# Sample rows' short convolution, silu and norm moved into the recurrence's ninth tile, with the sample stage's loads reordered

**Profiler page.** How to read it: one execution, slowest core, us unless ns; L and a number is a source line. 1 busy time by engine, 2 the same in 40 slices (tenths; PEclk the granted TensorE clock), 3 DMA queues, 4 the chain that set the end, 5 groups by cost and what they waited for, 6 DMA issues and landing times. The chain is left out here.

```text
span 2126.7 us, 23555 instructions
## 1 busy us (share of the span) xinstructions
PE 1631.9 (77%) x8809; PEld 818.7 (38%) x8809; DVE 1277.5 (60%) x2217; ACT 440.6 (21%) x1178; POOL 685.5 (32%) x571
## 2 busy tenths in 40 slices
PE   3699978897989955767675167888984499999980
PEld 2344334232323302656565134445542233333330
DVE  3999889888888854767764553566755111111117
ACT  2200000000000014545452012333330011111111
POOL 1146546554555632242431000000001243434413
PEclk9799965998989956888887567999996699999995
DMA  8688999999999994011100642010000899999857
GB/s 299 212 292 307 417 418 411 421 421 421 419 422 422 421 402 178 22 48 32 31 17 21 194 164 101 35 42 33 25 35 33 359 354 397 409 422 393 320 155 276
DMA packets 132104, 521.04 MB, mean 245 GB/s; under 512 B 27500, under 2 KB 49324, under 8 KB 88191
## 3 DMA queue, kind: packets, MB, share of 16 engines
q0 software_dynamic: 63792, 416.02, 48.6%
q1 hardware_dynamic: 67942, 103.46, 14.2%
q10 hardware_dynamic: 256, 0.07, 0.0%
HBM read 551.46 MB, written 52.89 MB: 284 GB/s over the span
## 5 line engine op out<-in xcount | busy, mean ns | idle before, releaser
L477 DVE TENSOR_TENSOR ram<-ram 128x2048 f32<-128x2048 f32 x128 | 293.1, 2290 | 74.9 <-DMA ram<-in_cache_k,pd_pages 71.5
L574 PE MATMUL ps<-ram 128*128 128x512 f32 (+1 forms) x768 | 311.3, 559 | 0.0
L484 DVE TENSOR_REDUCE ram<-ram 128x32 f32<-128x2048 f32 x128 | 291.5, 2278 | 0.0
L340 POOL DMA_INDIRECT ram<-in_cache_k,pd_pages x128 | 166.5, 1301 | 306.9 <-DVE ram L484 282.2
L347 POOL DMA_INDIRECT ram<-in_cache_v,pd_pages x128 | 209.8, 1639 | 102.9 <-PE ps L586 47.6
L586 PE MATMUL ps<-ram 128*32 128x512 f32 x1024 | 168.7, 751 | 95.6 <-DMA ram<-in_cache_v,pd_pages 88.4
L574 PEld LDWEIGHTS ps<-ram 128*128 128x128 f32 x768 | 149.0, 217 | 174.9 <-issue 174.9
L572 PE MATMUL ps<-ram 128*128 128x512 f32 x384 | 178.7, 620 | 0.0
L1725 POOL DMA_DIRECT2D scr_hn<-am_hn x9 | 6.1, 676 | 473.7 <-DVE am_hn L1856 473.7
L2329 PE MATMUL ps<-arena,ex_xT 128*64 128x512 f32 x704 | 155.9, 596 | 0.0
L399 ACT ACTIVATE ram<-ps 128x512 f32<-128x512 f32 (+1 forms) x75 | 41.0, 546 | 548.1 <-PE ps L574 332.7
(11 more groups left out here) (396 smaller groups left out, 2453.9 us busy)
## 6 DMA issues: line engine op xcount, KB each, us to landing
scr_ys<-ex_y SPq DMA_DIRECT2D x64, 256.0 KB, 7.2
ram<-in_w_in SPq DMA_DIRECT2D x7, 2048.0 KB, 20.7
scr_proj<-ram SPq DMA_DIRECT2D x39, 256.0 KB, 7.0
scr_projT<-ram SPq DMA_DIRECT2D x27, 256.0 KB, 8.3
ram<-scr_projT SPq DMA_DIRECT2D x8, 786.0 KB, 5.1
ram<-in_x SPq DMA_DIRECT2D x9, 512.0 KB, 4.3
x<-scr_proj SPq DMA_DIRECT2D x1, 4608.0 KB
am_x<-in_x SPq DMA_DIRECT2D x9, 512.0 KB, 3.6
```

What stands on the lines that cost most here:

```text
L340: pool.indirect_dma_start(out=keys[:, j % RING].rearrange("p a c -> p (a c)"), out_offset=None, in_=A["cache_k"].rearrange("g (l a) c -> ( ...
L477: v.tensor_tensor(keys[:, j % RING], keys[:, j % RING], bc(q[:, b:b + 1, :], P, CHUNK, HW), ALU.mult).then_inc(k_mult, 1)
L484: v.tensor_reduce(s[:, b % 2, CHUNK * i:CHUNK * (i + 1), :], keys[:, j % RING].rearrange("p a (c j) -> p a c j", j=DQ), AX_X, ALU.add).the ...
L574: last = pe.matmul(ps[:, 4 + u % 4, 0:wd], xT[:, t, c * P:(c + 1) * P], w_in[:, n % NW, c, 0:wd], start=(c == 0), stop=(c == KD - 1))
```

**Old kernel.**

| what | value |
|---|---|
| median of 3 runs | 2128.44 us |
| profiled execution, its span | 2128.49 us, 2126.7 us |
| recurrence's turns and the end of that stage | to about 1172 us |
| sample stage's first load issued | 1174.34 us |
| sample stage's first transpose on TensorE; its state products end | 1212.64 us; 1227.22 us |
| state load: from issue to landing | 11.5 us |
| next stage's first work on TensorE | 1256.00 us |
| last tile's output store issued (recurrence) | 1166.71 us |
| 1040 to 1080 us: PE, VectorE busy | 29.39 of 40 us, 30.46 of 40 us |
| 860 to 1165 us: longest sum of TensorE's waits | 25.9 us, for VectorE's level operations |
| granted TensorE clock, 1040 to 1080; 1172 to 1256 us | 0.87; 0.50 |

**Task.**

```python
def gdn_branch(xc, z, a, b, conv_prev, s0, ...):
    ext = jnp.concatenate([conv_prev, xc], axis=1)
    conv = jax.nn.silu(sum(ext[:, i:i + t] * w_conv[i] for i in range(CONV_W)))   # CONV_W = 4
    q, k, v = jnp.split(conv, [GDN_QK_W, 2 * GDN_QK_W], axis=-1)                  # 4 heads of 128 each
    q = l2norm(q.reshape(bsz, t, GDN_HEADS, GDN_DK)) * (GDN_DK ** -0.5)
    k = l2norm(k.reshape(bsz, t, GDN_HEADS, GDN_DK))
    ...
    o, s_new = gdn_chunked(pad(q), pad(k), pad(v), pad(g), pad(beta), s0)
    o = rmsnorm(o, w_gnorm) * jax.nn.silu(z)
```

**Change tried.** The cached rows are laid out by channel on the host and loaded as `hist` beside the taps. In the turn that convolves the ninth tile, VectorE computes the new token's tap and the cached rows' taps for the 8 sample columns and puts their sum into the columns of the convolved tile. Silu, turn and norm then are those of the tile. SyncE stores the 8 rows of the normed tile, and the sample stage begins by loading them; the factor 0.5 of v, which the tile leaves out, is applied there. The state load is the sample stage's second. `sample_norm` is called in turn 4 in place of turn 9, and its stores and those of the gates are issued inside the loop of turns.

```diff
@@ recurrence
     NB = CONV_CH // P
+    hist, sc = at("hist", [P, NB, BS, EDGE]), at("sc", [P, NB, BS])
+    OD_AT = 4
+    r0 = LP - LAST * P
@@ gdn_sp
         sp.dma_start(w_conv[:], A["w_conv_t"]).then_inc(w_loaded, 16)
+        sp.dma_start(hist[:], A["state_conv_t"]).then_inc(w_loaded, 16)
...
                 sp.dma_start(w_sub[:], A["w_subln"].partition_broadcast(BS * H)).then_inc(od_loaded, 16)
-        sp.wait_ge(od_ready, 1)
-        for b in range(BS):
-            sp.dma_start(A["mix"][LP + b, HW:2 * HW].rearrange("(h j) -> h j", h=H), od[b * H:(b + 1) * H, :]).then_inc(out_done, 16)
+                sp.dma_start(A["gates_s"][0], gu[r0:r0 + BS, LAST, :]).then_inc(out_done, 16)
+                sp.dma_start(A["gates_s"][1], bu[r0:r0 + BS, LAST, :]).then_inc(out_done, 16)
+            if t == OD_AT + 1:
+                sp.wait_ge(od_ready, 1)
+                for b in range(BS):
+                    sp.dma_start(A["mix"][LP + b, HW:2 * HW].rearrange("(h j) -> h j", h=H), od[b * H:(b + 1) * H, :]).then_inc(out_done, 16)
+            if t == LAST:
+                sp.wait_ge(qkv_ready, 3 * TILES)
+                sp.wait_ge(qk_ready, 2 * H * TILES)
+                sp.dma_start(A["rows_s"].rearrange("a b c -> b a c"), qkv[r0:r0 + BS, LAST % 2, :, :]).then_inc(out_done, 16)
         sp.wait_ge(s_ready, 4 * TILES)
         sp.dma_start(A["p_gdn"].rearrange("h k v -> k h v"), S[:]).then_inc(out_done, 16)
-        sp.dma_start(A["gates_s"][0], gu[r0:r0 + BS, last, :]).then_inc(out_done, 16)
-        sp.dma_start(A["gates_s"][1], bu[r0:r0 + BS, last, :]).then_inc(out_done, 16)
@@ gdn_dve, tap
+            if i < CONV_W - 1 or t == LAST:
+                ch.done(last)
+            else:
                 last.then_inc(conv_ready, 1)
+            if i == CONV_W - 1 and t == LAST:
+                part = slice(g * HB, (g + 1) * HB)
+                ch.sync()
+                v.tensor_tensor(cv[:, part, r0:r0 + BS], sc[:, part, :], hist[:, part, :, 2], ALU.add).then_inc(conv_ready, 1)
+
+        def sample_taps():
+            now = cs[:, LAST % 2, :, EDGE + r0:EDGE + r0 + BS]
+            dve.wait_ge(cs_loaded[LAST % 2], 16 * (LAST // 2 + 1))
+            ch.done(v.tensor_tensor(sc[:], now, bc(w_conv[:, :, EDGE:CONV_W], P, NB, BS), ALU.mult))
+            ch.link(v.tensor_tensor(hist[:].rearrange("p n b i -> p n i b"), hist[:].rearrange("p n b i -> p n i b"),
+                                    bc(w_conv[:, :, 0:EDGE].rearrange("p n (i o) -> p n i o", o=1), P, NB, EDGE, BS), ALU.mult))
+            for i in range(2):
+                ch.link(v.tensor_tensor(sc[:], sc[:], hist[:, :, :, i], ALU.add))
@@ gdn_dve, the turns
             if norms:
                 norm_begun(t + 1)
+            if t + 2 == LAST:
+                sample_taps()
...
-            if t == TILES:
+            if t == OD_AT:
                 sample_norm()
@@ phase_sample_gdn, SyncE
-                for dst, src in [(taps[:, 0:CONV_W - 1, :], A["state_conv"]),
-                                 (taps[:, CONV_W - 1, :], A["proj"][row0:row0 + BS, 0:CONV_CH]),
-                                 (w_conv[:].rearrange("p i c -> p (i c)"), A["w_conv"].rearrange("i c -> (i c)").partition_broadcast(BS)),
-                                 (gate[:], ...), (beta[:], ...), (w_gn[:], ...), (ones[:], A["ones"])]:
+                sp.dma_start(rows[:], A["rows_s"].rearrange("a b (h j) -> (b h) a j", h=H)).then_inc(rows_in, 16)
+                sp.dma_start(state[:], A["state_gdn"].rearrange("i k v -> k i v")).then_inc(s_loaded, 16)
+                for dst, src in [(gate[:], ...), (beta[:], ...), (w_gn[:], ...), (ones[:], A["ones"])]:
                     sp.dma_start(dst, src).then_inc(loaded, 16)
                 for b in range(BS):
                     sp.dma_start(z[b * H:(b + 1) * H, :], ...).then_inc(loaded, 16)
-                sp.dma_start(state[:], A["state_gdn"].rearrange("i k v -> k i v")).then_inc(s_loaded, 16)
...
-                sp.wait_ge(qkv_ready, 2)
-                sp.dma_start(A["rows_s"].rearrange("a b c -> b a c"), qkv[:]).then_inc(rows_out, 16)
-                sp.wait_ge(rows_out, 16)
-                sp.dma_start(rows[:], A["rows_s"].rearrange("a b (h j) -> (b h) a j", h=H)).then_inc(rows_in, 16)
@@ phase_sample_gdn, VectorE
-                ch.link(v.tensor_tensor(taps[:], taps[:], w_conv[:], ALU.mult))
...
-                v.tensor_tensor(qk_rows, qk_rows, bc(rn[:].rearrange("p (h o) -> p h o", o=1), BS, 2 * H, DK), ALU.mult).then_inc(qkv_ready, 1)
...
-                ch.link(v.tensor_tensor(u[:], rows[:, 2, :], u[:], ALU.subtract))
+                ch.link(v.scalar_tensor_tensor(u[:], rows[:, 2, :], 0.5, u[:], ALU.mult, ALU.subtract))
```

More of the change, by code:

```diff
@@ L156 @@
           "gd_vb": 22080, "gd_kbg": 23104, "gd_kw": 24128, "gd_dtu": 25152, "gd_osq": 25664,
-          "gd_cv": 26176, "gd_w_conv": 27712, "gd_egrow": 32320, "gd_kT": 33856, "gd_qT": 34368, "gd_kbT": 34880, "gd_cs": 35392, "gd_TT": 41536, "gd_full": 42560,
+          "gd_cv": 26176, "gd_w_conv": 27712, "gd_hist": 27760, "gd_sc": 28048, "gd_egrow": 32320, "gd_kT": 33856, "gd_qT": 34368, "gd_kbT": 34880, "gd_cs": 35392, "gd_TT": 41536, "gd_full": 42560,
           "gd_LT": 43584, "gd_prod": 44608, "gd_nwT": 45120, "gd_qgT": 45632, "gd_qkT": 46656, "gd_u": 47680, "gd_low": 48192, "gd_on": 48704,
@@ L751, in gdn_sp @@
                 sp.dma_start(w_sub[:], A["w_subln"].partition_broadcast(BS * H)).then_inc(od_loaded, 16)
-        sp.wait_ge(od_ready, 1)
-        for b in range(BS):
-            sp.dma_start(A["mix"][LP + b, HW:2 * HW].rearrange("(h j) -> h j", h=H), od[b * H:(b + 1) * H, :]).then_inc(out_done, 16)
+                sp.dma_start(A["gates_s"][0], gu[r0:r0 + BS, LAST, :]).then_inc(out_done, 16)
[8 more added lines that the diff above has]
+                sp.dma_start(A["rows_s"].rearrange("a b c -> b a c"), qkv[r0:r0 + BS, LAST % 2, :, :]).then_inc(out_done, 16)
         sp.wait_ge(s_ready, 4 * TILES)
         sp.dma_start(A["p_gdn"].rearrange("h k v -> k h v"), S[:]).then_inc(out_done, 16)
-        last = TILES - 1
-        r0 = LP - last * P
-        sp.dma_start(A["gates_s"][0], gu[r0:r0 + BS, last, :]).then_inc(out_done, 16)
-        sp.dma_start(A["gates_s"][1], bu[r0:r0 + BS, last, :]).then_inc(out_done, 16)
-        sp.wait_ge(out_done, 48 + 16 * BS)
+        sp.wait_ge(out_done, 16 * (4 + BS))
         sp.wait_ge(on_stored, 16 * TILES)
@@ L928, in first_tap @@
                 if t == 0:
-                    act.wait_ge(w_loaded, 16)
+                    act.wait_ge(w_loaded, 32)
                     act.wait_ge(edge_ready, 1)
@@ L1023, in tap @@
                 last = v.scalar_tensor_tensor(cv[:, b, :], cs[:, t % 2, b, i:i + P], w_conv[:, b, i:i + 1], cv[:, b, :], ALU.mult, ALU.add)
-            if i == CONV_W - 1:
+            if i < CONV_W - 1 or t == LAST:
+                ch.done(last)
+            else:
                 last.then_inc(conv_ready, 1)
-            else:
-                ch.done(last)
+            if i == CONV_W - 1 and t == LAST:
[10 more added lines that the diff above has]
+                ch.link(v.tensor_tensor(sc[:], sc[:], hist[:, :, :, i], ALU.add))
         def silu(t, g):
@@ L1414, in phase_sample_gdn @@
         state = sb("state", [P, N, DV])
-        taps, w_conv = sb("taps", [BS, CONV_W, CONV_CH]), sb("w_conv", [BS, CONV_W, CONV_CH])
-        th, qkv, sq = sb("th", [BS, CONV_CH]), sb("qkv", [BS, 3, H * DK]), sb("sq", [BS, 8, DK])
-        ss, rn, rt = sb("ss", [BS, 8]), sb("rn", [BS, 8]), sb("rt", [BS, 8])
         z, zt, zg, w_gn = sb("z", [N, DV]), sb("zt", [N, DV]), sb("zg", [N, DV]), sb("w_gn", [N, DV])
@@ L1426, in phase_sample_gdn @@
         s1, r1, r2 = sb("s1", [N, 1]), sb("r1", [N, 1]), sb("r2", [N, 1])
-        loaded, rows_out, rows_in = sem("loaded"), sem("rows_out"), sem("rows_in")
-        steps, conv_ready, th_ready, qkv_ready = sem("steps"), sem("conv_ready"), sem("th_ready"), sem("qkv_ready")
+        loaded, rows_in, steps = sem("loaded"), sem("rows_in"), sem("steps")
         eg_ready, zt_ready, diag_ready = sem("eg_ready"), sem("zt_ready"), sem("diag_ready")
@@ L1437, in phase_sample_gdn @@
         s_loaded, o_ready, stored = sem("s_loaded"), sem("o_ready"), sem("stored")
-        LOADS = 7 + BS
+        LOADS = 4 + BS
         row0 = CONV_W - 1 + LP
@@ L1443, in _ @@
             def _(sp):
-                n = 0
-                for dst, src in [(taps[:, 0:CONV_W - 1, :], A["state_conv"]),
-                                 (taps[:, CONV_W - 1, :], A["proj"][row0:row0 + BS, 0:CONV_CH]),
-                                 (w_conv[:].rearrange("p i c -> p (i c)"), A["w_conv"].rearrange("i c -> (i c)").partition_broadcast(BS)),
-                                 (gate[:], A["gates_s"][0].rearrange("b (h o) -> (b h) o", o=1)),
+                sp.dma_start(rows[:], A["rows_s"].rearrange("a b (h j) -> (b h) a j", h=H)).then_inc(rows_in, 16)
```

(10 more changed lines are left out.)

**Outcome.** Run time stayed within half a per cent, down by 0.44%.

The changed kernel takes 2118.43 us, the median of 6 runs (2112.64 to 2122.11), against 2128.1 us before (6 runs, 2121.3 to 2129.64): a ratio of 0.9956, 95% interval 0.9936 to 0.9977. Six more runs on another occasion gave 2115.13 us against 2129.06 us (17 runs), ratio 0.9938 (0.9918 to 0.9958). It is faster by 10 to 14 us, and the forecast was 20. The trace that came with the first result is of the fastest of the six, 2112.64 us with a span of 2110.8 us.

The account below looks back on a forecast made before the run. Stages run in sequence between barriers, so the paths inside the recurrence and sample stage bound the time. Sample stage -19.5, tail -5.8, moved work +5 gave -20.3 us, so 2108 us, range 2102 to 2115.

Parts of the forecast that it names:

- the sample stage's gain: Sample stage: dropping the 8 rows' arithmetic and store and loading rows first gains 19.5 us, with VectorE reaching 1208.5.
- The path runs through VectorE's arithmetic: Sample stage: the path runs through VectorE's 22.2 us of row arithmetic, the rows' trip through memory, then TensorE.
- The rotation of q and k becomes the later branch: Sample stage after the change: q-k load, 7.8 us of rotation and 0.6 us of product bring VectorE to 1208.5.
- the load of 4608 KB: Sample stage's q and k load: issued at 1188.73 in the old profile, estimated to land near 1200.
- The recurrence's tail gives 5.8 us: Recurrence's end: moving the norm saves about 3.8 us, and issuing eight row stores and the gates earlier 2 us more.
- 5 us for the moved norm and the small operations: Recurrence's turns: about 3.8 us for the moved norm plus some 2 us of sample-row operations, charged as 5 us.

**Why the prediction was right in its direction and wrong in its size.**

**Outcome.** Forecast: 2108 us, from 20 us less; measured: 2118.43, and 2115.13 in a second set, so 10 to 14 us less. Faster was right; the time lies outside the forecast range of 2102 to 2115. Two terms of the sum were mis-sized, the sample stage's gain (19.5 forecast, 19.7 by its own terms; 17.0 measured) and the cost of what was moved into the recurrence (5 forecast, 7.6 measured). With the recurrence's tail at 6.6 for 5.8 they make the forecast 20.3 us 16.0 in the traces; of the rest, down to the measured 10 to 14, the cause stays open.

**Main cause of the gain.** The sample stage, from its first load to the next stage's first matmul, became 17 us shorter (81.66 to 64.69), because the normed rows are there when the stage begins. Two chains that ended together were cut at once: VectorE's 22.2 us of arithmetic on the 8 rows, and the rows' store and reload, which were behind bulk loads in SyncE's queue. The arithmetic alone is worth nothing: with it left out of the old kernel, TensorE's product was read by VectorE 53.9 us after the first load, exactly as with it, and the kernel took 2129.3 us against 2127.5. With both chains cut the read came at 36.8. What the rows' new place is worth alone was not measured cleanly: with the rows loaded first but the arithmetic and its three loads put back, the read came at 52.6 us and the kernel took 2133.2 us against 2127.7, but those loads, now behind the 2 MB state load, let the arithmetic start 21.4 us after the first load in place of 11.3. With the old start that run's own 31.2 us would put the read at 42.5 us, an estimate.

**"The path runs through VectorE's arithmetic": wrong as a reading, harmless in the sum.** The timeline showed VectorE busy until 1207.83 and the rows' store issued at 1207.86, so the arithmetic looked like the sole cause. But the reload behind that store went 36.4 us after the first load with the arithmetic and 36.5 without it, so the queue's chain was as long and could not be seen in that row. The forecast did not suffer, as the change removed both; that was luck. The Trainium skill, "DMA: Bandwidth & Descriptors", section "Queues, rings and completion order", says that each DMA engine consumes a ring's descriptors in ring order. The run without the arithmetic agrees: a 48 KB store issued 28.2 us into the stage let its reload go only 8.3 us later, as the core's transfers fell from 386 to 16 GB/s, whereas one issued 33.5 us into the stage, with the arithmetic, took 2.8 us.

**"The rotation of q and k becomes the later branch": right.** VectorE now waits 14.18 us for that load. The step that was mis-sized is the load of 4608 KB: forecast to land near 1200, about 25.7 us after the first load; it landed at 28.4. The forecast gave it 11.3 us from its issue; it took 16.2 us, the first 3 with the core's transfers at 115 GB/s, though it was issued 2.3 us sooner in the stage than before. In the old kernel without the arithmetic it took 14.9 us. Neither the values' load behind it (28.15 us with that load held back) nor the state load's place (28.50 with it behind the small loads) is the reason; why it starts slowly stays open. The product read came at 36.8 us, not 34.2, so the stage gave 17.0 us in place of 19.5.

**"The recurrence's tail gives 5.8 us": right, a little more, 6.6.** From the recurrence's last output scaling to the sample stage's first load, 15.83 us became 9.19. With the norm and its eight stores alone moved it became 9.49, so the gates' two stores, issued earlier, bring 0.3.

**"5 us for the moved norm and the small operations": too little, 7.6.** I had charged 5 of the 5.8 us of their own durations, as if some were hidden. The norm was not: its turn grew by 6.3 us (36.09 to 42.34). The norm stopped TensorE for 3.65 us at the lower clock, and the granted clock was 0.50 until 16 us into the turn, where before it had risen in the second window of 4 us. With the norm alone moved the clock was late in the same way and the turn took 42.36 us; with the norm alone put back it rose in the second window and the turn took 36.25. The Trainium skill, "TensorE: Matmul & The Clock Gate", Part 1, calls the throttled state the default, which activity releases; the windows here agree, with the rise coming only after TensorE had again been busy. The small operations for the sample rows cost 0.7 to 1.2 us in their turn (36.78 us; 36.09 and 35.62 in two traces without them). Moving the norm thus cancelled its own gain at the tail: the kernel before with the norm alone moved took 2130.6 us, ratio 1.0011 (0.9993 to 1.0028). The changed kernel with the norm put back took 2117.5 us, 2.3 more than the changed kernel measured beside it, so a small gain of the move within the change is not excluded.

**What the sum left out.** Against before's trace, that of a changed kernel's execution near the median (2115.4 us) has +7.6 in the turns, -6.6 at the tail, -16.7 in the sample stage, and +2.6 in the parts whose code is unchanged but for one small load: -13.1 us. Across nine traces the part before the turns' first output took 914.5 to 923.7 us and the part behind the sample stage 866.1 to 876.0, with no visible relation to the edits. The code's own share, 338.0 to 322 us, is 16 us. Whether 2 to 3 us are lost behind the sample stage because of the change, or by chance, stays open: 870.7 us in before's one trace, 872.5 and 875.7 in two kernels whose sample stage still took 81.6 us.

The clock granted behind the sample stage differs between traces as well. A window of 20 us some 305 us after the next stage's start shows it; the granted clock is the third number from the end. Before:

```profile
1561.00:1581.00 20.00, 17.48 (x79) 10.73 (x78) 9.24 (x36) 4.45 (x11) 0.00 (x0) 1.00 0.01 1
```

Changed:

```profile
1542.30:1562.30 20.00, 17.48 (x72) 11.39 (x71) 9.24 (x36) 4.46 (x11) 0.00 (x0) 0.84 0.00 1
```

TensorE was as busy in both and was granted 1.00 and 0.84. The change is not what makes this difference: the old kernel without the arithmetic, whose sample stage is as long as before, has 0.84 there too:

```profile
1559.20:1579.20 20.00, 17.48 (x70) 10.91 (x69) 8.41 (x30) 3.48 (x9) 0.00 (x0) 0.84 0.01 1
```

**What to carry to other kernels.**

Before pricing the removal of work that feeds a store, ask when that store could have gone and landed without it: the issuing queue's rows, and what is still in the queue, make a second chain that the profile does not name while both end together. Here removing 22.2 us of arithmetic alone gave nothing. Work moved to a place where TensorE waits for it at its low clock can cost more than its own duration, here 6.3 us for 3.9; price it from the windows of granted clock. And a part saved behind one wait is worth only the distance to the next: here removing 22 us of arithmetic and a round trip through memory gave 17, up to the landing of a bulk load.

**What was not expected of the hardware.**

- A 48 KB store took 2.8 us until its reload could be issued when it was issued 33.5 us into the stage, with the bulk loads nearly through, and 8.3 us when it was issued 28.2 us into it, 13 us behind their issue.
- With three loads of 384 KB in all, on 8 partitions, put behind the 2 MB state load, the small loads that release the engines had all landed 20.7 us after the stage's first load, against 12.8 without them; with the same loads ahead of the state load, in the kernel before, all had landed at 11.3 us.
- A pause of 3.65 us on TensorE at granted clock 0.50 put off the clock's rise from the second window of 4 us in the turn to the fifth, and the turn grew by 6.3 us, 2.6 beyond the pause.
